# First half's values by stationary weights, sample sums in one bank, six weight buffers in the opening, an eighth gather slot

**Trace summary.** How to read it: one execution, slowest core, us unless ns; L and a number is a source line. 1 busy time by engine, 2 the same in 40 slices (tenths; PEclk the granted TensorE clock), 3 DMA queues, 4 the chain that set the end, 5 groups by cost and what they waited for, 6 DMA issues and landing times.

```text
span 3064.0 us, 28135 instructions
## 1 busy us (share of the span) xinstructions
PE 2658.1 (87%) x7653; PEld 1314.3 (43%) x7653; DVE 2092.9 (68%) x5123; ACT 1290.1 (42%) x3718; POOL 1192.4 (39%) x1104
## 2 busy tenths in 40 slices
PE   7898999999998887888899878887899977777877
PEld 6665555555544442333354434332444432222222
DVE  2546666787676666777766776777666777677666
ACT  1113344656444443445443444445444444444444
POOL 2002443434443433443443344444444444444442
PEclk9999999999999999999999999999999999999999
DMA  7867999999999999999999999999999999999998
GB/s 280 314 247 276 413 409 420 413 385 388 420 402 420 420 421 389 422 420 390 421 421 420 391 394 409 421 421 388 420 419 419 416 418 417 419 406 416 413 421 341
DMA packets 183690, 1214.97 MB, mean 397 GB/s; under 512 B 20738, under 2 KB 21262, under 8 KB 50021
## 3 DMA queue, kind: packets, MB, share of 16 engines
q0 software_dynamic: 155904, 1124.11, 89.2%
q1 hardware_dynamic: 27629, 89.08, 7.8%
HBM read 1208.47 MB, written 38.37 MB: 407 GB/s over the span
## 4 chain that ended last, share of the span: by engine, by line
DMA 41%; PE 39%; ACT 8%; DVE 8%; issue 3%; POOL 1%; DVEq 0%; ACTq 0%; POOLq 0%
DMA RING<-in_peer_uv,idx 40%; PE PSUM L1117 24%; PE PSUM L833 9%; DVE RING L1716 5%; ACT diag L1286 2%; ACT L1282 2%; ACT gate L1283 1%; ACT L1262 1%; PE PSUM L845 1%; ACT act_h L1282 1%; PE PSUM L815 1%; DMA RING<-in_peer_uv,pidx 1%; DVE H L1328 1%; PE PSUM L1108 1%; PE PSUM L931 1%
## 5 line engine op out<-in xcount | busy, mean ns | idle before, releaser
L1117 PE MATMUL PSUM<-RING,diag 128*128 128x512 f32 (+1 forms) x4160 | 2008.1, 619 | 353.9 <-ACT diag L1286 350.3
L784 POOL DMA_INDIRECT RING<-in_peer_uv,idx x1024 | 1142.4, 1116 | 1630.0 <-PE PSUM L1117 1523.9
L1716 DVE CUSTOM_DVE_ANT_0 RING<-RING,H 128x1024 f32<-128x1024 f32 x1032 | 1264.1, 1225 | 746.8 <-DMA RING<-in_peer_uv,idx 738.8
L1117 PEld LDWEIGHTS PSUM<-RING,diag 128*128 128x128 f32 (+1 forms) x4160 | 753.7, 192 | 1445.7 <-ACT diag L1286 798.6
L1282 ACT ACTIVATE act_h<-dots 128x1 f32<-128x1 f32 x1040 | 208.0, 200 | 1082.4 <-DVE dots L1716 1080.8
L1286 ACT ACTIVATE diag<-ident,gate 128x128 f32<-128x128 f32 x1024 | 411.1, 402 | 40.1 <-PE PSUM L1117 6.8
L833 PE MATMUL PSUM<-HT,WCH 128*128 128x264 f32 (+1 forms) x1664 | 405.4, 391 | 9.2 <-DMA WCH<-in_w_in_ab 8.2
L833 PEld LDWEIGHTS PSUM<-HT,WCH 128*128 128x128 f32 x1664 | 318.6, 194 | 114.1 <-issue 63.4
L1283 ACT ACTIVATE gate<-act_h,ex 128x1 f32<-128x1 f32 x1024 | 301.5, 294 | 33.2
L1282 ACT ACT_TABLE_LOAD x92 | 118.0, 1283 | 7.6 <-DVE dots L1716 6.0
L1162 ACT ACTIVATE YT<-PSUM 128x264 f32<-128x264 f32 (+2 forms) x68 | 27.0, 397 | 176.8 <-PE PSUM L833 168.6
(11 more groups left out here) (213 smaller groups left out, 1427.9 us busy)
## 6 DMA issues: line engine op xcount, KB each, us to landing
WCH<-in_peer_wq SPq DMA_DIRECT2D x64, 512.0 KB, 7.9
WCH<-in_w_in_ab SPq DMA_DIRECT2D x48, 512.0 KB, 8.2
RING<-in_peer_uv,idx POOLq DMA_INDIRECT x1024, 12.6
out_win_k_sample<-in_state_win_k POOLq DMA_DIRECT2D x8, 2016.0 KB, 10.8
out_win_v_sample<-in_state_win_v POOLq DMA_DIRECT2D x8, 2016.0 KB, 9.4
WCH<-in_w_out_ab SPq DMA_DIRECT2D x16, 512.0 KB, 7.8
X<-in_x_prompt SPq DMA_DIRECT2D x4, 512.0 KB, 12.1
RING<-in_state_win_k SPq DMA_DIRECT2D x8, 256.0 KB, 5.7
```

The lines of the kernel that those rows point to most:

```text
L784: pool.indirect_dma_start(rows[:, use % SLOTS, :], None, peer_uv.rearrange("l e n -> (l e) n"), bass.IndirectOffsetOnAxis(ap=at, axis=0),) ...
L1117: last = nc.tensor.matmul(PSUM[0:out_n, accumulator(n) + half, :], diag[:, use % DIAGS, 0:out_n], rows[:, use % SLOTS, D + half * 512:D + ...
L1716: V.tensor_tensor_reduce(out=u, in0=u, in1=row, scale=1.0, scalar=0.0, op0=ALU.mult, op1=ALU.add, accum_out=dots[:, tau % SETS, k:k + 1]). ...
```

**Starting point.**

| what | value |
|---|---|
| time, median of 3 runs (lowest to highest) | 3061.72 us (3061.52 to 3066.41) |
| profiled execution: its own time, its span | 3065.96 us, 3064.0 us |
| TensorE busy | 2658.1 us (87%) |
| VectorE busy | 2092.9 us (68%) |
| ScalarE busy | 1290.1 us (42%) |
| gathers from the expert table | 1,024, median 12.6 us from issue to landing |
| first dot product after a gather | 269.86 us |
| chain that ended last, by engine | DMA 41%, TensorE 39%, ScalarE 8%, VectorE 8% |

**Reference program.**

```python
# layer 0
h = rms_norm(x, norm_mix[0])
p = h @ w_in                      # 3072 columns: gate B, gate C, xv, q, k, v (512 each)
u = gate_c * xv
y_a = gate_b * conv3(u)
y_b = dilated_attention(q, k, v)  # sample tokens read a cache of 1024 rows of k and v
x = x + concat([y_a, y_b]) @ w_out
# each layer
def peer_ffn(h, wq, subkeys, u_tab, v_tab):
    q = (h @ wq).reshape(chunk, 8, 2, 128)
    s = einsum('nhcd,hckd->nhck', q, subkeys)
    sv, si = top_k(s, 16)
    cs, ci = top_k(pairwise sums of sv, 16)
    expert = i1 * 128 + i2
    act = gelu(einsum('nd,nhkd->nhk', h, u_tab[expert]))
    return einsum('nhk,nhkd->nd', softmax(cs) * act, v_tab[expert])
```

**Modification.**

- The first half's v is computed like q and k: the weights are stationary and the 264 tokens move. The result, transposed (vT), is turned back by TensorE transposes, four for each of two prompt tiles and four for the sample rows.
- The opening's weight chunks use six buffers (three of them in the ring's memory) until the first expert query weights; then three.
- The sample tokens' attention outputs no longer go through one bank and one masking per sample. The probabilities of each sample stand in columns of their own with zeros elsewhere, so that all eight samples add into one PSUM bank; one masking and one pair of matmuls per 128 columns then gathers them. They are placed at attention steps 9 to 14.
- The ring has 8 slots. The memory comes from the DMA descriptor scratch, which is set to 8,192 bytes.
- The pace of the cache copies is moved, and the subkeys of layer 0 are loaded later.

```diff
+NW_FIRST = 6
-SLOTS = 7
+SLOTS = 8
+OUTPUTS_AT = {9: (0,), 10: (1, 2), 11: (3, 4), 12: (5,), 13: (6,), 14: (7,)}
...
         for c in range(CA):
-            out.append((("v", b, c), 2.8))
+            out.append((("p", b, "v", c), 2.8))
         for j in range(BT):
             out.append((("kn", b, j), 1))
         out.append((("own",), 1))
+        for j in range(BT):
+            out.append((("vn", b, j), 1))
+        out.append((("vs",), 1))
...
-                out.append((("so", m - 9), 1))
-        out.append((("gathered",), 1))
+                for n in OUTPUTS_AT.get(m, ()):
+                    out.append((("so", n), 1))
+                if m == BT * NH - 1:
+                    out.append((("masked",), 1))
+                if m == BT * NH:
+                    out.append((("gathered",), 1))
...
+def chunk_homes():
+
+    chunks = chunk_list()
+    cut = chunks.index(("q", 0, 0, 0))
+    last, homes, after = {}, [], {}
+    for n in range(len(chunks)):
+        usable = range(NW_FIRST if n < cut else NW)
+        home = min(usable, key=lambda b: last.get(b, b - NW_FIRST))
+        if home in last:
+            after[last[home]] = n
+        last[home] = n
+        homes.append((home, sum(h == home for h, _ in homes)))
+    return homes, after
...
-                if piece in CHUNKS and CHUNKS.index(piece) + NW < len(CHUNKS):
+                if piece in CHUNKS and CHUNKS.index(piece) in AFTER:
                     wait_full(sp, piece)
-                    load_chunk(CHUNKS.index(piece) + NW)
+                    load_chunk(AFTER[CHUNKS.index(piece)])
...
                 if piece == ("own",):
-                    sp.dma_start(sk_nat0, peer_subkeys[0]).then_inc(sk_loaded, 16)
...
+                if piece == ("gathered",):
+                    sp.wait_ge(so_done, B)
+                    sp.dma_start(sk_nat0, peer_subkeys[0]).then_inc(sk_loaded, 16)
...
-            for n in range(NW):
+            for n in range(NW_FIRST):
                 load_chunk(n)
...
-            pace = ([("p", 0, "q", 1), ("p", 0, "q", 3), ("p", 0, "k", 1), ("p", 0, "k", 3), ("v", 0, 1), ("v", 0, 3)]
+            pace = ([("p", 0, "q", 0), ("p", 0, "q", 3), ("p", 0, "k", 2), ("p", 0, "v", 0), ("p", 0, "v", 2)]
                     + [("p", 0, kind, c) for kind in "cxb" for c in (1, 3)]
-                    + [("so", 3), ("wo", 0, 0), ("wo", 0, 3), ("wo", 0, 6)])
+                    + [("so", 2), ("so", 5), ("so", 7), ("wo", 0, 1), ("wo", 0, 4)])
...
-                wait_emptied(pe, ("so", b))
+            def gather_heads():
+
+                pe.wait_ge(own_weighed, 1)
+                pe.wait_ge(sy_masked, 1)
                 for c in range(CA):
-                    last = nc.tensor.matmul(PSUM[:, 6, c * B + b:c * B + b + 1],
-                                            masked[b % 2][0:NH, c * P:(c + 1) * P], ones[0:NH, :], start=False, stop=True,
-                                            skip_group_check=True)
+                    out = PSUM[:, 6, c * B:(c + 1) * B]
+                    nc.tensor.matmul(out, v_own[0:B, c * P:(c + 1) * P], ident[0:B, 0:B], start=True, stop=False)
+                    last = nc.tensor.matmul(out, masked[:, c * P:(c + 1) * P], by_sample, start=False, stop=True)
...
-                out = open_bank(("so", b))
                 for c in range(2):
-                    last = nc.tensor.matmul(out[0:NH, :], SPT[:, c, b * NH:(b + 1) * NH],
-                                            kv[:, n % NKV, c, :], start=(c == 0), stop=(c == 1))
-                close_bank(last, ("so", b))
-                if b:
-                    gather_heads(b - 1)
+                    last = nc.tensor.matmul(PSUM[0:B * NH, 7, :], SPT[:, c, b, :], kv[:, n % NKV, c, :],
+                                            start=(b == 0 and c == 0), stop=(b == B - 1 and c == 1))
+                last.then_inc(so_done, 1)
...
+                if kind == "vn":
+                    j = piece[2]
+                    transposes(piece, P, [vT[:, c, j * P:(j + 1) * P] for c in range(CA)])
+                if kind == "vs":
+                    transposes(piece, P, [vT[:, c, BN:HT_N] for c in range(CA)])
...
-            def sample_output(b):
-
-                wait_full(dve, ("so", b))
-                if b >= 2:
-                    dve.wait_ge(sy_done, b - 1)
-                emptied(V.tensor_tensor(masked[b % 2][0:NH, :].rearrange("p (h d) -> p h d", h=NH),
...
+            def sample_masked():
+
+                dve.wait_ge(so_done, B)
+                V.tensor_tensor(masked.rearrange("p (h d) -> p h d", h=NH),
+                                PSUM[0:B * NH, 7, :].rearrange("p (h d) -> p h d", h=NH),
+                                sel_b[0:B * NH, :].unsqueeze(2).to_broadcast([B * NH, NH, HD]), ALU.mult).then_inc(sy_masked, 1)
...
-    nc = _bacc.Bacc("TRN2", target_bir_lowering=False, num_devices=1)
+    nc = _bacc.Bacc("TRN2", target_bir_lowering=False, num_devices=1, dynamic_dma_scratch_size=8192)
```

More of the change, by code:

```diff
@@ L300, in jobs_of @@
     kind = piece[0]
-    if kind in ("hT", "p", "v", "kn", "wo", "wt", "skT", "pp", "pps", "pl", "q", "sc"):
+    if kind in ("hT", "p", "v", "kn", "vn", "vs", "wo", "wt", "skT", "pp", "pps", "pl", "q", "sc"):
         return [piece]
@@ L318, in jobs_of @@
         return out
-    if kind in ("qrep", "so"):
+    if kind == "qrep":
         return [piece]
@@ L432, in build @@
         o += KV
-        masked = (RING[:, o:o + DA], prod[:, 0:DA])
+        masked = RING[0:B * NH, o:o + DA]
         o += DA
-        sk_nat0 = RING[:, o:o + HC * P].rearrange("p (h d) -> p h d", h=HC)
-        o += HC * P
+        sk_nat0 = RING[:, 0:HC * P].rearrange("p (h d) -> p h d", h=HC)
+        block_step = B * NH + NH
+        SPT_all = RING[:, o:o + 2 * B * block_step]
+        SPT_blocks = SPT_all.rearrange("p (t b n) -> p t b n", t=2, b=B)[:, :, :, 0:NH]
+        SPT = SPT_all.rearrange("p (t n) -> p t n", t=2)[:, :, 0:B * B * NH].rearrange("p t (b n) -> p t b n", b=B)
+        o += 2 * B * block_step
+        wch_first = RING[:, o:o + (NW_FIRST - NW) * KD * WC].rearrange("p (w k n) -> p w k n", w=NW_FIRST - NW, k=KD)
+        o += (NW_FIRST - NW) * KD * WC
+        vT = X[:, 3:5, :].rearrange("p s d -> p (s d)")[:, 0:CA * HT_N].rearrange("p (c n) -> p c n", c=CA)
         q_s, k_s, v_s, unew, v_own = (RING[:, o + n * DA:o + (n + 1) * DA] for n in range(5))
@@ L497, in build @@
         o += NS
-        SPT = SC[:, o:o + 2 * B * NH].rearrange("p (t n) -> p t n", t=2)
-        assert o + 2 * B * NH <= T * HC * NK
+        assert o <= T * HC * NK
         CHUNKS = chunk_list()
+        HOMES, AFTER = chunk_homes()
         PSUM = ctx.enter_context(nc.psum_tensor("PSUM", [P, 8, 512], f32))
@@ L511, in build @@
         sk_loaded = sem("sk_loaded")
-        w_loaded = [sem(f"w_loaded{n}") for n in range(NW)]
+        w_loaded = [sem(f"w_loaded{n}") for n in range(NW_FIRST)]
         kv_loaded = [sem(f"kv_loaded{n}") for n in range(NKV)]
@@ L538, in build @@
         k_scored = sem("k_scored")
+        so_done = sem("so_done")
+        sy_masked = sem("sy_masked")
         sy_done = sem("sy_done")
@@ L588, in rows_by, with chunk_buffer @@
             return sum(len(slots) for slots in NORMS[:e]) + (len(NORMS[e]) if n is None else n)
+        def chunk_buffer(home):
+            return WCH[:, home, :, :] if home < NW else wch_first[:, home - NW, :, :]
         def wait_chunk(eng, piece):
-            n = CHUNKS.index(piece)
-            eng.wait_ge(w_loaded[n % NW], 16 * (n // NW + 1))
-            return WCH[:, n % NW, :, :]
+            home, use = HOMES[CHUNKS.index(piece)]
+            eng.wait_ge(w_loaded[home], 16 * (use + 1))
+            return chunk_buffer(home)
         block = ctx.enter_context(nc.Block())
@@ L606, in load_chunk @@
                 if piece[0] == "p":
-                    src = w_in_ab[0, "bcxqk".index(piece[2]) * CA + piece[3]]
+                    src = w_in_ab[0, "bcxqkv".index(piece[2]) * CA + piece[3]]
                 elif piece[0] == "v":
@@ L613, in load_chunk @@
                     src = peer_wq[piece[1], piece[3]]
-                sp.dma_start(WCH[:, n % NW, :, :], src).then_inc(w_loaded[n % NW], 16)
+                home = HOMES[n][0]
+                sp.dma_start(chunk_buffer(home), src).then_inc(w_loaded[home], 16)
             def load_norm(e):
@@ L634, in load_kv @@
                     else:
-                        wait_full(sp, ("so", n - NKV - B))
+                        sp.wait_ge(so_done, n - NKV - B + 1)
                 sp.dma_start(kv[:, a, 0, :], cache[0, b, PAST - P:PAST, :]).then_inc(kv_loaded[a], 16)
@@ L651, in front @@
                         store(win_v_prompt[0, t * P:(t + 1) * P, :], VN[:, t, :])
+                if kind == "vn":
+                    wait_emptied(sp, piece)
+                    store(win_v_prompt[0, piece[2] * P:(piece[2] + 1) * P, :], VN[:, piece[2], :])
                 if kind == "kn":
@@ L669, in front @@
                     t = BT + piece[1] - 4
```

(53 more changed lines are left out.)

**After the run.** New time over old: 0.9879, so faster.

The changed kernel takes 3028.43 us (median of 4 runs, 3027.77 to 3029.79) against 3064.06 us of the kernel before in the same comparison: a ratio of 0.9879, 95% interval 0.9865 to 0.9894, some 36 us less. The forecast was 3022 us, with 2992 to 3043 as its range.

What follows compares the result with a forecast made beforehand. TensorE was taken to bound the opening up to the first gather, and full DMA engines the gathers after it. From 3061.7 us, 25 for the opening and 15 for the eighth slot came off: 3022 us, range 2992 to 3043.

Steps and rivals of the forecast that it cites:

- The opening is carried by TensorE, and what is saved there reaches the end: Up to the first gather, near 257 us, TensorE carries the chain; time saved there reaches the end nearly undiminished.
- Six weight buffers take 13 and 6 us off two waits: Opening: requesting chunks about 22 us ahead cuts 13 and 6 us from weight-load waits of 15.49 and 7.69 us.
- Values as four chunks like q's take 14.4 instead of 22.25 us, and transposes take 3 back: Opening's v matmuls: 14.4 us as four chunks instead of 22.25, plus 3 us for transposes: 5 us less.
- The sample sums give 5 us: Opening: seven steps each lose a 0.98 us gathering and some of the 1.39 us behind it: 5 us.
- the 1.39 us that the forecast called a pause: Opening's sample sums: a 1.39 us pause behind each step's gathering, of which some was to go.
- The eighth slot gives 15 us, between nothing and 40, by bridging short holes: Gathers: a queue longer by one gather, about 2.6 us, bridges holes where TensorE frees slots late: 15 us, range 0-40.
- The other side: the halved scratch holds back the gathers, 2% of the rate: Gathers: halved descriptor scratch slows issue, +54 us over 2,700 us, eating the opening's 25: about 3090 us; slower 0.04.
- 4 us had been held back from the opening's sum: Opening's savings sum to about 29 us, of which 25 were let reach the end.

**Why the prediction was right, and where its terms were not.**

The kernel became 36 us faster because its opening became 23.5 us shorter and because an eighth gather slot kept the DMA engines busier in the first two thirds of the gathers. Using seven of the eight slots cost about 15 us again (3046.1 us; 17.7 us in the profile behind the opening). In the opening, computing the values as before cost 9.2 us again at the first dot product, three weight buffers 7.5 us, and the sample sums in one bank by themselves gave 6.2 us. Each of these three is from one profile, and profiles with one and the same opening differed there by up to 2.5 us (244.9 to 247.4 us).

- *The opening is carried by TensorE, and what is saved there reaches the end.* This held to a good part: the opening's 23.5 us are in the end of the changed kernel. It did not hold in full in every run: with only the sample sums changed, the first dot product came 6.2 us earlier and the time was the same within 5 us. The opening's end was also read too early: the kernel before issued its first gather at 263.2 us, not near 257.
- *Six weight buffers take 13 and 6 us off two waits.* This step failed. The 15.49 and 7.69 us were read as idle time; they are pieces of a chain, from the issue of a load to its landing, and TensorE worked on earlier chunks meanwhile. Its idle time before these chunks was 8.2 and 0.65 us. A loss that the forecast had not counted stood behind the longer pause: the kernel before ran the next chunk at a granted clock of 0.54 of full speed, for 6.85 instead of 3.6 us. With three buffers again the opening grew by 7.5 us, not 19.
- *Values as four chunks like q's take 14.4 instead of 22.25 us, and transposes take 3 back.* The mechanism was right, the term too small: 9.2 us, not 5. With the values as before, the matmuls of q, k and v took 52.6 instead of 45.5 us, 7.1 of the 7.85 forecast. The 3 us taken back for transposes were the error: they fall into a wait for the first softmax and cost nothing there. And 1.7 us of the 9.2 are one chunk that ran at a granted clock of 0.68 instead of 1.00; an execution with the changed kernel's own opening had that too, so it need not be the values' gain.
- *The sample sums give 5 us.* They gave 6.2. But the 1.39 us that the forecast called a pause is no pause: TensorE does scores, transposes and weighted sums there. What went is 8.3 us of small gathering matmuls, replaced by 3.4 us of others, and idle time came in for a load of the sample cache that now is wanted earlier (3.2 us in the changed kernel, 2.4 us with only the sums changed). That leaves 2.5 us; another 2.5 us is one weight chunk and one sum that the kernel before ran at granted clocks of 0.80 and 0.69 (4.75 instead of 3.78 us, 3.43 instead of 1.88).
- *The eighth slot gives 15 us, between nothing and 40, by bridging short holes.* This held: about 15 us by the times, and 14.5 us net in the profile of the changed kernel. That it came so near was luck in the size, for the forecast had not counted the holes. They are now shown. Most come where VectorE takes the sums of squares of a normalisation and ScalarE waits for them: at one such place the DMA share fell to 0.47 for 10 us with seven slots and to 0.64 with eight. Seven steps of 1.9 to 3.1 us, each about one gather, make most of the gain, six of them behind such sums of squares, and from 2200 us on there is none. The Trainium skill, "DMA: Bandwidth & Descriptors", section "Where 436 GB/s comes from", puts the ceiling of the 16 ports at 435 GB/s; the trace agrees in that no stretch of 10 us shown here went above 424.
- *The other side: the halved scratch holds back the gathers, 2% of the rate.* It did not: in the steady stretch of 2200 to 2900 us the rate with the small scratch and seven slots was 416 GB/s, as before, and from 800 to 2200 us it was 411 GB/s in both. The scratch was not changed by itself: the runs with it and seven slots took 3 to 9 us longer from the first dot product to the end, and whether any of that is the scratch is open.

The total came out within 6.4 us of the forecast by luck in part, because errors stood against each other: the weight buffers were put 11.5 us too high, the values 4 us and the sums 1 us too low, and 4 us had been held back from the opening's sum. A right total does not confirm such terms; the runs that undo one part do.

**What to carry to other kernels.**

Before a wait in the chain is counted as a saving, look in the engine's timeline at how long it truly stood still: here 8.2 us of a 15.5 us wait, and 0.65 of 7.7. A deeper ring of buffers in front of a saturated queue gives nothing where the queue is full and about one transfer at each place where the consumer is held up for longer than the queue lasts; so look for such places by stretches of 10 us, since means over 200 us hide them. The place to shorten here is ScalarE's wait of 7.3 us for the sums, with a finished dot product behind it; that was not tried. An extra step is free where its engine waits anyway, as the transposes were.

**What the runs showed that was not expected.**

The worth of a slot falls steeply: using six of the eight slots took 3095.8 us, seven 3046.1 us and all eight 3028.4 us, which is 50 us and then about 15 us (by the ratios to the kernel before), while the median landing in the steady stretch rose from 10.3 to 12.8 to 15.2 us at 416, 416 and 418 GB/s. And a pause of 6.35 us on a weight load cost more than itself: the chunk behind it ran at a granted clock of 0.54, near the lower of the two levels (1.2 of 2.4 GHz), and took 3.2 us longer. Behind pauses on weight loads of up to 3.1 us, with three weight buffers again, the chunks took their usual 3.6 to 3.8 us. The length of the last pause does not settle it: with those three buffers a chunk behind pauses of only 0.64 and 1.84 us, with little work between them, ran at 0.68 and took 5.4 us, and the same pause of 5.4 us ahead of the first expert query chunks was followed by a clock of 1.00 in one run and of 0.71 in another. Executions with one and the same opening differed so too, 42.9 against 45.5 us for the chunks of q, k and v. A gain of 2 us in one profile of such a stretch is therefore no evidence.
